# Decoder step with routed experts: the down weights' loads move from ScalarE's queue into SyncE's, and the input turn becomes plain matmuls

## The chip, the cores and the metric

The kernel runs on one core of one Trainium2 chip. The metric is the device time of one execution in microseconds (us); lower is better. TensorE is PE, VectorE DVE, ScalarE ACT, GpSimd POOL, SyncE SP.

## The reference

One layer of a decoder, in float32, for 256 prompt rows and 8 sample rows of width 1024. A combined projection feeds retention and a block-sparse attention over a paged cache; their outputs are gated, merged and added to the input. Then come the experts, which is the part that the change touches: 32 experts of width 256, two chosen for each row.

```python
a = jnp.einsum('bld,edf->blef', h, w_gate)      # (1024 -> 256), 32 experts
u = jnp.einsum('bld,edf->blef', h, w_up)
act = jax.nn.silu(a) * u * combine[..., None]   # combine: two experts a row, else 0
return jnp.einsum('blef,efd->bld', act, w_down) # (256 -> 1024)
```

A last RMS norm gives the result. Each expert's gate and up weights are 1 MiB each (2.097 MB together), its down weights 1 MiB (1.049 MB).

## The kernel before, in words

The program is written engine by engine, with semaphores between the engines. The first 500 us are projection, retention, attention and routing; the rest, from about 511 us, is the expert stage.

*The expert stage.* Expert steps e = 0 to 31 run in order on PE. In step e, PE multiplies the 32 gathered rows of expert e by its gate and up weights (`gate_up`, L1186, counted by semaphore `e_GU`); in even steps it turns the gathered rows of the next pair of experts (`x_tr`, L1173: 8 calls, one for each 128 features, of 64 rows, counted by `e_T`); ACT takes the silu, DVE the product, and PE turns that (`h_tr`, L1199). Experts are summed in groups of four (`quad_down`, L1266, which calls `down`, L1209): in steps 4q + 5 and 4q + 6, for group q, the four experts' hidden rows are multiplied by the first and then the second half of their `w_down` columns. Each half raises `e_D` by one, so group q is done when `e_D` is 2(q + 1). Two matmuls a half add the rows to the accumulators (`quad_half`, L1241). The last group's two halves come after the loop; the second of them waits for a semaphore of its own, `d_last`, and behind it stand the last adds, the final norm and the outputs. POOL gathers the rows of each pair of experts with an indirect DMA, two pairs ahead.

*The weights' buffers.* There are `SETS` = 7 buffers for gate and up weights and 7 for down weights; expert e uses number e % 7. The first seven of each are loaded by SP ahead of the stage or at its start (L459 to L486). From then on SP issues gate and up weights of expert e when PE has done step e - 7's gate and up products (L488 to L490), and ACT issues the down weights: in steps e = 6, 10, ..., 30, after its copies, it calls `next_downs(q)` (L820), which waits for `e_D` of 2(q + 1) and then issues four down loads at once. Of experts 28 to 31 the two column halves are loaded apart (`down_half`, L815): the first half of 28 to 30 is issued with expert 27, that of 31 and all second halves after group 6. After its loop SP waits for all gate and up products and loads the last norm's weights into `gain` (L504).

Of the kernel before, what the change touches and what calls it, by code (L numbers as in the profile page):

```python
# [22 lines left out]
P = 128  # L23
DM = 1024
KT = DM // P
# [9 lines left out]
NE = G * EPG  # L35
DE = 256
FB = DE // P
CAP = 32
# [9 lines left out]
SETS = 7  # L48
# [126 lines left out]
def build(nc, x_prompt, x_sample, cache_k, cache_v, state_ret, page_table, norm_mix, w_in, w_ret_o, w_att_o,  # L175
# [3 lines left out]
    with ctx:  # L179
# [3 lines left out]
        def pb(name, shape):  # L183
            return ctx.enter_context(nc.psum_tensor(name, shape, F32))

        def sem(name):
            return ctx.enter_context(nc.semaphore(name))
# [76 lines left out]
        xg = [rows_b[2 * CAP * i:2 * CAP * (i + 1), :] for i in range(2)]  # L264
# [4 lines left out]
        down_w = [None, None, zflat[:, 4096:6144], hT[:, :, :].rearrange("p a b -> p (a b)")[:, 0:2048],  # L269
                  scr[:, 0:2048], qb_all[:, :, :].rearrange("p a b -> p (a b)"), cst[:, COL["causal"][0]:COL["causal"][0] + 2048]]  # L270
# [47 lines left out]
        zps = [pb(f"zps{i}", [P, 512]) for i in range(2)]  # L318
# [5 lines left out]
        def cc(name, rows=P):  # L324
            a, b = COL[name]
            return cst[0:rows, a:b]

        ident, ones, upper = cc("ident"), cc("ones"), cc("upper")
# [35 lines left out]
        e_T, e_Tc, e_GU, e_sg, e_ac, e_H, e_Hc, e_D, e_Dc = map(sem, (  # L364
            "e_T", "e_Tc", "e_GU", "e_sg", "e_ac", "e_H", "e_Hc", "e_D", "e_Dc"))
        e_pick, e_pickT, e_pickTc, e_S, e_Sc, e_C = map(sem, ("e_pick", "e_pickT", "e_pickTc", "e_S", "e_Sc", "e_C"))
        gu_in = [sem(f"gate_up_in{i}") for i in range(SETS)]
        d_in = [sem(f"down_in{i}") for i in range(SETS)]
        o_w, d_last, past_wait = map(sem, ("o_w", "down_last", "past_wait"))
# [9 lines left out]
        def _(sp):  # L379
# [70 lines left out]
            def gate_up_in(b, e):  # L450
                for a, w in enumerate((w_gate, w_up)):
                    sp.dma_start(gate_up_w[b][:, a, :],
                                 w[0, bass.ds(e, 1)].rearrange("o (p k) f -> p (o k f)", k=KT)).then_inc(gu_in[b], 16)

            def down_in(b, e):
                sp.dma_start(down_w[b].rearrange("p (f n) -> p f n", f=FB),
                             w_down[0, bass.ds(e, 1)].rearrange("o (f p) n -> p (o f) n", p=P)).then_inc(d_in[b], 16)
# [27 lines left out]
            sp.wait_ge(h2_root, 1)  # L485
            down_in(5, 5)  # L486

            for e in range(SETS, NE):  # L488
                sp.wait_ge(e_GU, e + 1 - SETS)
                gate_up_in(e % SETS, e)  # L490

            sp.wait_ge(t_exp, 1)
            extra = sp.value_load(texp_i[0:1, XT:XT + 1], min_val=0, max_val=XT)
# [121 lines left out]
        def _(act):  # L615
# [158 lines left out]
            for k in range(8):  # L774
                m, q = 80 + k, N_ROWS + k
# [21 lines left out]
            def silu(par, n):  # L797
                act.wait_ge(e_GU, n)
                act.activation(hid[par], nps[par][:, 0:64], ACT.Silu).then_inc(e_sg, 1)  # L799

            def h_copy(par, q, i, n, used):
                act.wait_ge(e_H, n)
                if used is not None:
                    act.wait_ge(e_D, used)
                copy(acT[q % 2][:, 64 * i:64 * (i + 1)], nps[par][:, 256:256 + FB * CAP]).then_inc(e_Hc, 1)

            def y_copy(bank, rows, half, n):
                act.wait_ge(e_D, n)
                copy(ysb[rows, 512 * half:512 * (half + 1)], bank[rows, :]).then_inc(e_Dc, 1)

            def down_in(e):
                act.dma_start(down_w[e % SETS].rearrange("p (f n) -> p f n", f=FB),
                              w_down[0, bass.ds(e, 1)].rearrange("o (f p) n -> p (o f) n", p=P)).then_inc(d_in[e % SETS], 16)

            def down_half(e, half, signal):  # L815
                act.dma_start(down_w[e % SETS].rearrange("p (f n) -> p f n", f=FB)[:, :, 512 * half:512 * (half + 1)],
                              w_down[0, bass.ds(e, 1), :, 512 * half:512 * (half + 1)].rearrange("o (f p) n -> p (o f) n", p=P)
                              ).then_inc(signal, 16)

            def next_downs(q):  # L820

                act.wait_ge(e_D, 2 * (q + 1))
                for e in range(4 * q + SETS, min(4 * q + SETS + 4, NE)):
                    if e < NE - 4:
                        down_in(e)
                    else:
                        down_half(e, 0, d_in[e % SETS])
                if 4 * q + SETS + 4 >= NE:
                    for e in range(NE - 4, NE):
                        down_half(e, 1, d_last)  # L830

            def pick_copy(q, rows, n):
                act.wait_ge(e_pickT, n)
                copy(pickT[q % 2][0:rows, :], zps[0][0:rows, 0:T]).then_inc(e_pickTc, 1)

            for e in range(NE):
                silu(e % 2, e + 1)
                if e >= 5 and e % 4 in (1, 2):
                    y_copy(zps[1], slice(0, P), e % 4 - 1, 2 * (e // 4 - 1) + e % 4)
                h_copy(e % 2, e // 4, e % 4, e + 1, 2 * (e // 4 - 1) if e >= 8 else None)  # L840
                if e % 4 == 2:
                    pick_copy(e // 4, P, e // 4 + 1)
                if e % 4 == 2 and e >= 6 and 4 * (e // 4 - 1) + SETS < NE:
                    next_downs(e // 4 - 1)
            for half, bank in enumerate((zps[1], nps[0])):
                y_copy(bank, slice(0, P), half, 2 * NQUAD - 1 + half)
            act.wait_ge(t_exp, 1)
# [29 lines left out]
        def _(pe):  # L877
            pe.wait_ge(s_ident, 16)

            def tr(out, in_, rows):  # L880
                return pe.transpose(out, in_, ident[0:rows, 0:rows])  # L881
# [13 lines left out]
            for t, r in enumerate(ROWS):  # L895
                mm = pe.matmul(bps[:, P * t:P * t + r], st[0:r, 9 + t:10 + t].to_broadcast([r, P]), ident[0:r, 0:r],
                               start=True, stop=True)
# [122 lines left out]
            for m in range(2 * N_IN):  # L1020
# [20 lines left out]
                if m == 63:  # L1041
                    pe.wait_ge(d_N, 1)
                    pe.wait_ge(r_N, 2 * RH)
                    for j in range(2):
                        mm = tr(nps[0][:, P * j:P * (j + 1)], ydec[:, P * j:P * (j + 1)], P)
# [55 lines left out]
            for h in range(AH):  # L1101
                c, hc = h // 4, h % 4
                mm = pe.matmul(mps[:, NB * h:NB * (h + 1)], vo[:, P * hc:P * (hc + 1)], ident[:, 64 * c + h:64 * (c + 1):AH],
                               start=True, stop=True)
# [18 lines left out]
            for n in range(N_O):  # L1123
                for fb in range(2):
                    m = 80 + 2 * n + fb
                    k = 2 * n + fb
# [12 lines left out]
            for t, r in enumerate(ROWS):  # L1139
                mm = tr(bps[0:r, 512 + 64 * t:512 + 64 * t + G + NE], lgs[:, P * t:P * t + r], G + NE)  # L1140
            mm.then_inc(t_log, 1)
            pe.wait_ge(t_oh, 1)
            for t in range(3):
                for u in range(t + 1):
                    lhs = ones[0:ROWS[u], :] if u < t else upper[0:ROWS[u], :]
                    mm = pe.matmul(mps[:, NE * t:NE * (t + 1)], lhs, oh[0:ROWS[u], u, :], start=(u == 0), stop=(u == t))
# [12 lines left out]
            for t, r in enumerate(ROWS):  # L1159
                mm = pe.matmul(mps[0:NE, 512:513], oh[0:r, t, :], ones[0:r, 0:1], start=(t == 0), stop=(t == 2))  # L1160
# [12 lines left out]
            def x_tr(par, x_value, copied, picked, rows):  # L1173

                if copied is not None:
                    pe.wait_ge(e_Tc, copied)
                if picked is not None:
                    pe.wait_ge(e_pickTc, picked)
                pe.wait_ge(x_in2[par], x_value)
                pe.sem_inc(past_wait, 1)  # L1180
                for k in range(KT):
                    at = slice(2 * CAP * par, 2 * CAP * par + rows)
                    mm = pe.transpose(zps[0][:, 2 * CAP * k:2 * CAP * k + rows], xg[par][0:rows, k:DM:KT], ident[at, at])
                mm.then_inc(e_T, 1)

            def gate_up(par, x, b, x_copied, landed):  # L1186
# [43 lines left out]
            def add_rows(t, q, half, rows):  # L1230

                return pe.matmul(accs[t][:, 512 * half:512 * (half + 1)], pickT[q % 2][0:rows, P * t:P * (t + 1)],
                                 ysb[0:rows, 512 * half:512 * (half + 1)], start=False, stop=True, skip_group_check=True)
# [26 lines left out]
            def pair_x(p):  # L1260
                x_tr(p % 2, 16 * (p // 2 + 1), p if p >= 1 else None, (p - 1) // 2 if p >= 3 else None, 2 * CAP)
# [36 lines left out]
            q = NQUAD - 1  # L1298
# [13 lines left out]
            with pe.If(extra > 0):  # L1312
                with pe.Fori(0, XT // 2) as j:
                    for a in range(2):
# [12 lines left out]
                        for half in range(2):  # L1327
                            for t in range(2):
                                mm = add_rows(t, 0, half, CAP)
# [494 lines left out]
```

## Time and profile before

| | us |
|---|---|
| median of 3 runs | 755.34 |
| lowest and highest run | 749.12, 759.85 |
| the profiled execution's own time | 759.85 |
| its span, first to last instruction | 757.9 |
| PE busy | 646.3 (85%) |
| DVE busy | 283.9 (37%) |
| ACT busy | 149.4 (20%) |
| POOL busy | 101.4 (13%) |
| mean granted TensorE clock | 0.931 |

The profile comes from the slowest of the three runs. Its times count from the first instruction. Matmuls are pipelined, so that PE's busy time is not PE at its peak. The granted clock is a share of 2.4 GHz; 0.50 is the level of 1.2 GHz. A row with ACTq or SPq is the issue of a DMA by that engine, and its duration the time of issuing.

### The profile page before, as it was taken

How to read it: one execution, taken by the hardware profiler on the slowest of the kernel's cores; microseconds unless marked ns; L12 is line 12 of the kernel's file. 1: busy time of each engine (PE TensorE's matmuls, PEld its weight loads, DVE VectorE, ACT ScalarE, POOL GpSimd, SP SyncE). 2: the span in 40 equal slices, each digit the busy share in tenths (PEclk: the TensorE clock that was granted, in tenths of full speed). 3: DMA queues.
4: the chain of work that ended last, by engine and by line, in shares of the span. 5: the costliest groups of instructions: out<-in, count | busy, mean ns of one | idle time of the engine just before them, and what ended most of it. 6: DMA issues, size and time to landing. Idle time of an engine off the chain costs nothing.

```text
span 757.9 us, 13519 instructions
## 1 busy us (share of the span) xinstructions
PE 646.3 (85%) x4941; PEld 453.0 (60%) x4941; DVE 283.9 (37%) x1552; ACT 149.4 (20%) x425; POOL 101.4 (13%) x136
## 2 busy tenths in 40 slices
PE   6999999799999499899998999828997947595784
PEld 4888888687888366655433877627654634353441
DVE  3004847978787476610000221344314210111103
ACT  3334224324226113010010000120110101010113
POOL 1455207320000123200000000011000000000000
PEclk9999999899999789899999999957899998897998
DMA  9938998899989688948999889677999999999841
GB/s 307 272 115 293 353 380 269 293 371 378 338 293 360 251 305 287 359 169 313 399 408 380 275 336 419 244 291 255 381 377 398 380 383 400 393 402 392 360 171 67
DMA packets 94901, 242.86 MB, mean 320 GB/s; under 512 B 8834, under 2 KB 54530, under 8 KB 86514
## 3 DMA queue, kind: packets, MB, share of 16 engines
q1 hardware_dynamic: 50162, 167.30, 58.6%
q10 hardware_dynamic: 39088, 57.61, 21.7%
q0 software_dynamic: 5584, 17.08, 6.9%
q8 instruction: 41, 0.67, 0.4%
q14 instruction: 26, 0.21, 0.1%
HBM read 234.88 MB, written 9.11 MB: 322 GB/s over the span
## 4 chain that ended last, share of the span: by engine, by line
PE 63%; DMA 25%; DVE 8%; issue 2%; ACT 1%; SPq 0%; ACTq 0%; DVEq 0%; POOLq 0%
PE zps L910 36%; PE nps L1068 5%; PE nps L1194 4%; PE zps L1217 4%; DMA ring_all<-in_w_down 3%; DMA qb<-in_w_down 3%; DMA out<-rows_a 3%; DMA zatt<-in_w_down 3%; DMA ring_all<-in_w_ret_o 3%; DMA cst<-in_w_down 2%; DMA gain<-v_rows 2%; DMA scr<-in_w_down 2%; PE nps L881 2%; DVE kall L1384 2%; PE zps L881 2%
## 5 line engine op out<-in xcount | busy, mean ns | idle before, releaser
L910 PE MATMUL zps<-hT,ring_all 128*128 128x264 f32 x1152 | 277.4, 397 | 1.6 <-DVE hT L1565 1.0
L910 PEld LDWEIGHTS zps<-hT,ring_all 128*128 128x128 f32 x1152 | 220.5, 196 | 46.9 <-issue 5.2
L1384 DVE CUSTOM_DVE_ANT_0 kall<-kall,qb 128x128 f32<-128x128 f32 x512 | 130.3, 321 | 66.0 <-DMA kall<-in_cache_k 63.1
L589 POOL DMA_INDIRECT rows_b<-h_rows,tidx_i x16 | 15.1, 944 | 358.8 <-DVEq L1653 197.4
L910 PE MATMUL zps<-headT,ring_all 128*128 128x264 f32 x256 | 58.5, 388 | 3.6 <-DMA ring_all<-in_w_ret_o 2.2
L910 PEld LDWEIGHTS zps<-headT,ring_all 128*128 128x128 f32 x256 | 48.2, 190 | 14.7 <-issue 4.7
L1068 PE MATMUL nps<-ring_all,zret 128*64 128x512 f32 x224 | 51.7, 599 | 2.9 <-DMA ring_all<-in_cache_v 2.9
L1727 DVE TENSOR_TENSOR qdT<-qdT,nps 128x64 f32<-128x64 f32 x32 | 7.1, 222 | 111.6 <-ACT qdT L799 111.3
L1384 DVE DVE_READ_ACCUMULATOR2_ANT scores<- 128x1 f32 x512 | 41.5, 81 | 0.0
L1552 DVE TENSOR_TENSOR hT<-zps,zatt 128x264 f32<-128x264 f32 x8 | 3.5, 433 | 93.3 <-PE zps L910 93.1
L1068 PEld LDWEIGHTS nps<-ring_all,zret 128*64 128x64 f32 x224 | 14.7, 136 | 31.9 <-issue 23.2
L1743 DVE TENSOR_TENSOR xs<-xs,zps 8x512 f32<-8x512 f32 x15 | 10.1, 675 | 60.3 <-PE zps L1236 60.3
L799 ACT ACTIVATE qdT<-nps 128x64 f32<-128x64 f32 x32 | 7.2, 224 | 119.4 <-PE nps L1194 112.3
L526 POOL TENSOR_TENSOR zt<-zt,cst 128x264 f32<-128x264 f32 x24 | 18.3, 762 | 89.6 <-ACT zret L680 89.6
L1217 PE MATMUL zps<-qb,scores 128*32 128x512 f32 x32 | 20.0, 760 | 9.9 <-DMA ring_all<-in_w_down 9.9
L633 ACT ACTIVATE zt<-zps 128x264 f32<-128x264 f32 x32 | 12.4, 389 | 80.0 <-PE zps L910 78.3
L1217 PE MATMUL zps<-zatt,scores 128*32 128x512 f32 x36 | 20.5, 699 | 8.4 <-DMA qb<-in_w_down 8.4
L1217 PE MATMUL zps<-cst,scores 128*32 128x512 f32 x32 | 20.0, 761 | 7.5 <-DMA zatt<-in_w_down 7.5
L1205 PEld LDWEIGHTS nps<-cst,qdT 64*64 64x64 f32 x128 | 7.0, 141 | 32.0 <-issue 31.4
L1217 PE MATMUL zps<-ring_all,scores 128*32 128x512 f32 x72 | 24.5, 699 | 1.3 <-issue 0.8
L1194 PE MATMUL nps<-ring_all,gain 128*32 128x128 f32 x640 | 23.8, 295 | 1.4 <-DVE gain L1720 0.9
L1217 PE MATMUL zps<-hT,scores 128*32 128x512 f32 x36 | 20.2, 690 | 4.8 <-DMA cst<-in_w_down 4.8
(365 smaller groups left out, 806.0 us busy)
## 6 DMA issues: line engine op xcount, KB each, us to landing
kall<-in_cache_k SPq DMA_DIRECT2D x64, 512.0 KB, 7.0
ring_all<-in_cache_v SPq DMA_DIRECT2D x56, 512.0 KB, 7.9
ring_all<-in_w_in ACTq DMA_DIRECT2D x26, 1024.0 KB, 10.6
ring_all<-in_w_gate SPq DMA_DIRECT2D x10, 1024.0 KB
ring_all<-in_w_up SPq DMA_DIRECT2D x10, 1024.0 KB
ring_all<-in_w_in SPq DMA_DIRECT2D x6, 1024.0 KB, 13.4
ring_all<-in_w_down ACTq DMA_DIRECT2D x6, 1024.0 KB, 26.5
kall<-in_w_gate SPq DMA_DIRECT2D x5, 1024.0 KB, 21.2
```

The source lines that it names most:

```text
L526: pool.tensor_tensor(zt[m % 2][:, :], zt[m % 2][:, :], cst[:, a:a + T], ALU.mult)
L589: pool.indirect_dma_start(out=rows, out_offset=None, in_=h2_rows, in_offset=bass.IndirectOffsetOnAxis(ap=col, axis=0), bounds_check=T - 1, ...
L633: return act.activation(out, in_, ACT.Copy)
L799: act.activation(hid[par], nps[par][:, 0:64], ACT.Silu).then_inc(e_sg, 1)
L881: return pe.transpose(out, in_, ident[0:rows, 0:rows])
L910: mm = pe.matmul(zps[m % 2][:, 0:T], w[:, k, P * fb:P * (fb + 1)], rhs[:, k, :], start=(k == 0), stop=(k == KT - 1))
L1068: mm = pe.matmul(nps[0][64 * c:64 * (c + 1), :], pw[:, 512 * p + 64 * b:512 * p + 64 * (b + 1)], pages[:, DM * k + 512 * c:DM * k + 512 * ...
L1194: mm = pe.matmul(nps[par][CAP * q:CAP * (q + 1), 0:P].rearrange("p (a f) -> p a f", a=2), x[:, 2 * CAP * k:2 * CAP * k + CAP], w[:, :, k, ...
L1217: mm = pe.matmul(bank[CAP * i:CAP * (i + 1), 0:512], acT[q % 2][:, 64 * i + CAP * f:64 * i + CAP * (f + 1)], down_w[b].rearrange("p (f n) ...
L1384: ins = v.tensor_tensor_reduce(kh, kh, qb[b % 2][:, P * h:P * (h + 1)], 1.0, 0.0, ALU.mult, ALU.add, scores[:, pg, AH * b + h:AH * b + h + 1])
L1727: v.tensor_tensor(hid[par], hid[par], nps[par][:, 64:128], ALU.mult).then_inc(e_ac, 1)
L1743: v.tensor_tensor(at, at, bank[0:NB, :], ALU.add).then_inc(e_Sc, 1)
```

## The change

Two edits. The issue of the down weights goes from ACT to SP, into the loop that issues gate and up weights: down load e follows the gate/up load of e + 4 (up to e = 11), later that of e + 2 (12 to 14 follow number 16), behind the same waits for `e_D` as before, except that both halves of experts 28 to 31 are now issued after `e_D` of 14, the first halves ahead of the second. ACT's functions for it go. And in `x_tr` the transpose by PE becomes a plain float32 matmul against the same identity, on the row tile at 0 or at 64.

```diff
@@ SP, after the first seven loads
+            def next_down(e):
+                sp.wait_ge(e_D, 2 * ((e - SETS) // 4 + 1))
+                down_in(e % SETS, e)
+
+            downs = SETS
             for e in range(SETS, NE):
                 sp.wait_ge(e_GU, e + 1 - SETS)
                 gate_up_in(e % SETS, e)
+                while downs <= min(e - (4 if e < 16 else 2), NE - 5):
+                    next_down(downs)
+                    downs += 1
+            for e in range(downs, NE - 4):
+                next_down(e)
+            sp.wait_ge(e_D, 2 * ((NE - 1 - SETS) // 4 + 1))
+            for half, signals in enumerate((d_in, None)):
+                for e in range(NE - 4, NE):
+                    sp.dma_start(down_w[e % SETS].rearrange("p (f n) -> p f n", f=FB)[:, :, 512 * half:512 * (half + 1)],
+                                 w_down[0, bass.ds(e, 1), :, 512 * half:512 * (half + 1)].rearrange("o (f p) n -> p (o f) n", p=P)
+                                 ).then_inc(signals[e % SETS] if signals else d_last, 16)
@@ ACT
-            def down_in(e):
...
-            def down_half(e, half, signal):
...
-            def next_downs(q):
-
-                act.wait_ge(e_D, 2 * (q + 1))
-                for e in range(4 * q + SETS, min(4 * q + SETS + 4, NE)):
-                    if e < NE - 4:
-                        down_in(e)
-                    else:
-                        down_half(e, 0, d_in[e % SETS])
-                if 4 * q + SETS + 4 >= NE:
-                    for e in range(NE - 4, NE):
-                        down_half(e, 1, d_last)
@@ ACT, in the loop over e
-                if e % 4 == 2 and e >= 6 and 4 * (e // 4 - 1) + SETS < NE:
-                    next_downs(e // 4 - 1)
@@ PE, x_tr
-                    mm = pe.transpose(zps[0][:, 2 * CAP * k:2 * CAP * k + rows], xg[par][0:rows, k:DM:KT], ident[at, at])
+                    mm = pe.matmul(zps[0][:, 2 * CAP * k:2 * CAP * k + rows], xg[par][0:rows, k:DM:KT], ident[at, at],
+                                   start=True, stop=True, tile_position=(2 * CAP * par, 0))
```

## Rows read from the trace of the kernel before

**Rows 1.** The page, busy tenths in 40 slices of 18.9 us.

```profile
PE   6999999799999499899998999828997947595784
...
DMA  9938998899989688948999889677999999999841
```

**Rows 2.** DMA totals: 519-549 (two rows), 549-716, 549-724, 716-731, 731-741 us.

```profile
DMA packets 1738, 11.35 MB, mean 378 GB/s; under 512 B 312, under 2 KB 312, under 8 KB 402
...
q0 software_dynamic: 240, 0.37, 4.7%
...
DMA packets 12545, 65.41 MB, mean 392 GB/s; under 512 B 1447, under 2 KB 1447, under 8 KB 7511
...
DMA packets 13011, 66.45 MB, mean 380 GB/s; under 512 B 1483, under 2 KB 1483, under 8 KB 7966
...
DMA packets 562, 1.26 MB, mean 84 GB/s; under 512 B 36, under 2 KB 36, under 8 KB 549
...
DMA packets 1410, 2.95 MB, mean 295 GB/s; under 512 B 96, under 2 KB 96, under 8 KB 1410
```

**Rows 3.** The chain that ended last: start us, us, what.

```profile
601.95 26.47 DMA ring_all<-in_w_down
...
702.56 17.94 DMA cst<-in_w_down
720.74 3.35 PE zps L1217 x16
...
731.06 9.22 DMA hT<-in_w_down
```

**Rows 4.** Timeline of SP's DMA issues: start us, us, engine, line, operation.

```profile
516.79 0.34 SPq L452 DMA_DIRECT2D ring_all<-in_w_gate  x1
...
545.66 0.33 SPq L452 DMA_DIRECT2D zatt<-in_w_gate  x1
...
681.83 0.43 SPq L452 DMA_DIRECT2D zdec<-in_w_up  x1
733.60 0.33 SPq L504 DMA_DIRECT2D gain<-in_norm_final  x1
```

**Rows 5.** Timeline of ACT, one DMA issue.

```profile
604.30 5.07 ACTq L812 DMA_DIRECT2D scr<-in_w_down  x1
```

**Rows 6.** Waits of SP from 480 us: us in total, times, longest.

```profile
SPq L452 <- PE nps L1194: 164.3, 25, 22.1
```

**Rows 7.** Busy time by window: us, each engine busy (x records), clock, DMA share, GB/s.

```profile
594.10:628.60 34.50, 20.87 (x335) 12.67 (x335) 5.77 (x13) 3.16 (x11) 1.87 (x2) 0.91 1.02 379
...
549.00:716.00 167.00, 129.15 (x1905) 75.68 (x1904) 31.26 (x89) 17.45 (x62) 8.43 (x9) 0.90 1.02 392
```

**Rows 8.** Timeline of PE, steps 6 and 30.

```profile
545.53 1.09 PE L1183 MATMUL zps<-cst,rows_b 64*128 64x64 f32 x8
546.55 0.62 PE L1217 MATMUL zps<-ring_all,scores 128*32 128x512 f32 x2
...
548.41 0.33 PE L1205 MATMUL nps<-cst,qdT 64*64 64x64 f32 x4
...
724.43 1.97 PE L1194 MATMUL nps<-kall,gain 128*32 128x128 f32 x64
```

**Rows 9.** The chain that ended last, at line 1103.

```profile
416.93 1.68 PE mps L1103 x16
```

**Rows 10.** Weight loads of lines 1183 and 1103: duration ns min/median/max, first and last start us.

```profile
L1183 PEld LDWEIGHTS zps<-cst,rows_b x128: 182/203/208, 511.4 to 713.5; 64*128 64x128 f32 x128
...
L1103 PEld LDWEIGHTS mps<-cst,zret x16: 190/192/192, 416.5 to 418.3; 128*128 128x128 f32 x16
```

**Rows 11.** Waits of PE from 510 to 742 us.

```profile
PE zps L1217 <- DMA ring_all<-in_w_down: 9.9, 1, 9.9
```

**Rows 12.** Busy time by window, as in rows 7.

```profile
527.90:531.70 3.80, 3.69 (x65) 3.00 (x65) 0.00 (x0) 0.04 (x1) 0.00 (x0) 0.50 1.04 360
```

**Rows 13.** Timeline of PE, step 3.

```profile
527.95 3.64 PE L1194 MATMUL nps<-zdec,gain 128*32 128x128 f32 x64
```

More of the change, by code:

```diff
@@ L809, in y_copy @@
                 copy(ysb[rows, 512 * half:512 * (half + 1)], bank[rows, :]).then_inc(e_Dc, 1)
-            def down_in(e):
-                act.dma_start(down_w[e % SETS].rearrange("p (f n) -> p f n", f=FB),
-                              w_down[0, bass.ds(e, 1)].rearrange("o (f p) n -> p (o f) n", p=P)).then_inc(d_in[e % SETS], 16)
-            def down_half(e, half, signal):
-                act.dma_start(down_w[e % SETS].rearrange("p (f n) -> p f n", f=FB)[:, :, 512 * half:512 * (half + 1)],
-                              w_down[0, bass.ds(e, 1), :, 512 * half:512 * (half + 1)].rearrange("o (f p) n -> p (o f) n", p=P)
-                              ).then_inc(signal, 16)
-            def next_downs(q):
-                act.wait_ge(e_D, 2 * (q + 1))
-                for e in range(4 * q + SETS, min(4 * q + SETS + 4, NE)):
-                    if e < NE - 4:
-                        down_in(e)
-                    else:
-                        down_half(e, 0, d_in[e % SETS])
-                if 4 * q + SETS + 4 >= NE:
-                    for e in range(NE - 4, NE):
-                        down_half(e, 1, d_last)
             def pick_copy(q, rows, n):
```

## The prediction

> **What bounds the kernel now.** I read the page's slices first [rows 1]: from the 29th slice (530 us) to the 37th the DMA engines are 9 tenths busy or more, while PE is not; in the last three slices they fall to 8, 4 and 1. The byte counts say it more sharply [rows 2]: from 549 to 716 us the core moves 65.41 MB at 392 GB/s; from 716 to 731 us only 1.26 MB; then 2.95 MB from 731 to 741 us. So the expert stage (after about 517 us) is bound by its transfers, and there is one hole of some 15 us near its end. The chain that ended last [rows 3] agrees: in each group of four experts it goes through a transfer of `w_down` (five of 16 to 26 us, of which two stand here), and the last of them was issued at 731.06 and landed at 740.28. Behind it 757.9 - 740.3 = 17.6 us remain, which the change leaves alone. The issues show why the hole exists [rows 3, 4]: SP has issued its last gate and up weights at 681.83, far ahead of need, while ACT issues `w_down` in bunches, each only after the down products of the group before. After 716 us only those bunches are left, and the last one (2.6 MB) has to wait for PE, which itself had waited for expert 27 until 720.74, where the chain passes from the transfer to PE [rows 3]. Bytes left over, nobody allowed to ask for them: that is the hole.
>
> **The change, part by part.**
>
> *The queue.* After it SP issues gate/up and down weights in the order of need. All 21 whole loads and 8 half loads move; SP needs 0.33 to 0.43 us to issue one [rows 4], 29 x 0.43 = 12.5 us, and it stood waiting for PE for 164.3 us of the stage in 25 waits [rows 6], so this costs nothing. ACT loses its 29 issues, one of which blocked it 5.07 us [rows 5]; ACT was busy 17.45 of 167 us [rows 7], PE was waiting for transfers at those places, so I count nothing. In the other direction: SP waits in order. Down load e now waits at the head of SP for e_D, and behind it stand the gate/up load two experts later (up to e = 15: four later) and, at the very end, the load of `gain` (issued at 733.60 before [rows 4]); that one is read only after the last sample add, over 5 us after the last landing, so it keeps its cover.
>
> *Where this opens a new hole.* The first down load, number 7, stands ahead of gate/up 12 and waits for e_D of 2, the end of the down products in expert step 6: they run from 546.55 to 548.41 [rows 8]. Before, SP did not wait for that: gate/up 7 went out at 516.79 and number 13, six further, at 545.66 [rows 4]. So after the change only numbers 7 to 11, 5 x 2.097 = 10.49 MB, are under way, and 0.37 MB of gathered rows [rows 2]. The stretch 519 to 549 moved 11.35 MB [rows 2]; 10.86 MB of it are through 1.2 us before its end, at 547.7. From issue to moving bytes it takes 2.2 us (issue 516.79, bytes from 519 on). Without anything else transfers begin again at 548.4 + 0.2 + 2.2 = 550.8: a new hole of 3.1 us.
>
> *The input turn.* `x_tr` goes from transposes to plain matmuls on 64 rows, 8 calls, 16 times. Before: 8 records between 545.53 and 546.55, 1.02 us [rows 8]. Line 1103 is the nearest row, an f32 matmul against the identity with 128 weight columns: 8 calls leave 16 records and took 1.68 us [rows 9]. Its weights are contiguous, those of `x_tr` step by 8 elements; loads took 192 and 203 ns [rows 10], so the step costs little by itself, but the upper bound from the rows is twice today's turn, 2.04 us. So +0.65 to +1.02 us a turn; I take +0.8. Less than +0.65 has no support but the clock (below). Sixteen turns are 13 us of PE. In the DMA-bound part they are hidden: PE was busy 20.87 of the 34.5 us of one group of four experts [rows 7]. If that cover went, 1.6 us a group would show. Before the first down load it does count: PE is the engine all wait for from 513 to 548, and turns 0, 1, 2, 3 and 4 lie ahead of e_D of 2. The third runs beside the tile counts on DVE and I leave it out: 4 x 0.8 = 3.2 us. SP starts again not at 550.8 but at 554.0. (The start of the stage, gate/up 7, is later by 0.8 us too; that shifts the drain to 548.5 and makes the hole 5.5 us, but not the restart.)
>
> One sentence of the Trainium skill speaks against this edit: the page "TensorE: Matmul & The Clock Gate", section Terms, calls the transpose mode four times faster for FP32. By that a turn would take 4 x 1.02 = 4.1 us. The trace of line 1103 bears out a factor of 2 only. What the factor 4 would make of the time is the third rival.
>
> *After the restart.* From there I see no second hole. Bytes queued ahead of each later wait: e_D of 8, for instance, is waited for behind gate/up 21; when gate/up 18 lands, three down and three gate/up loads are still queued, 9.4 MB or 24 us, and PE needs the products of step 18, some 6 us. Down loads then land just before need and not in bunches; PE idles about 2 us an expert and no more in one piece a group, of which the longest was 9.9 us [rows 11]. The stream runs at the pace of the bytes.
>
> *The sum.* Moved from 519 to 741 us: 11.35 + 65.41 + 1.26 + 2.95 = 80.97 MB; less 0.52 for `gain` and 10.86 before the new hole, 69.59 MB remain after 554.0. At which pace? At the mean of 549 to 716, 392 GB/s, 177.5 us. But a load counts only when its last engine is done, and in the old drain from 716 to 724 the engines ran out one after another (PE got expert 27 only at 720.7 [rows 3]): reckoned to 724, it is 66.45 MB in 175 us, 380 GB/s [rows 2], and 183.1 us. I take the second, as it is the landing that releases PE: last landing at 737.1. At the very end all eight halves wait for e_D of 14; gate/up 30 landed, PE needs gate/up and down products, 1.97 + 1.86 us [rows 8], 0.2 for SP and 2.2 for the first bytes, 6.3 us, while gate/up 31 gives 2.10 MB / 0.392 = 5.3 us. That hole of 1 us falls on the engines that are ahead; I add nothing at 380 and 1 us at 392 GB/s (731.5 + 1 = 732.5). Against 740.3 that is 3.2 us less, with 7.8 as the other end. What goes: a hole of 15 us. What comes: one of 5.5 us at 549, and the straggling of engines, which the old hole hid in part.
>
> The profiled execution took 759.85 us with a span of 757.9; it would be 756.6. It is the slowest of the three; 3.2 us off the median of 755.34 give 752.
>
> **The rivals.**
>
> *More is won (745 us).* From 527.9 us the granted clock was 0.50 (the 1.2 GHz level), after a stretch in which PE did only a turn by transposes and a few short matmuls; gate/up of expert 3, and of expert 4 after it, took 3.64 us [rows 12, 13] against 1.97 [rows 8]. If PE with twice the work in its turns keeps the 2.4 GHz level, 2 x 1.67 = 3.3 us come off the time to e_D of 2, the hole shrinks to 2 us, and with the last landing between the two paces it is at about 730: -10 us. For it: a dearer turn fills some of PE's wait for DVE ahead of expert 3. Against it: it fills only 0.8 us of it.
>
> *It ends on the other side (775 us).* PE falls so far behind that e_D comes later than SP's backlog lasts, and the transfers run dry at each group. At the 1.2 GHz level a gate/up takes 3.64 for 1.97 us. A group of four is about 18.3 us of PE at the high level (20.87 at a mean clock of 0.91 [rows 7]), some 5 us of hand-overs to ACT and DVE, 1.6 of dearer turns: 25 us against 12.6 MB / 0.392 = 32.1 us. With a share s at the low level it is 18.3 x (1 + 0.85 s) + 6.6; it reaches 32.1 at s = 0.46. At s = 0.8 it is 37.3, five groups x 5.2 = 26 us, less the 3 won: +23. For it: gaps now come at every expert. Against it: they are shorter than the 9.9 us of [rows 11]; the stage's clock is 0.90 now [rows 7].
>
> *The turn costs four times (761 us).* +3.1 us a turn, 4 x 3.1 = 12.4 before e_D of 2 instead of 3.2: restart 9.2 us later, last landing at 746.3, +6. For it only the sentence above; against it the two records a call of line 1103.
>
> *The change does not do what it says for the bytes (756 us).* The transfers are what bounds the stage, before and after; if the engines' straggling or the first hole grows by the 3 us that I win, nothing is left.
>
> **How the numbers follow.** Forecast 0.50, more won 0.20, nothing moved 0.14, factor four 0.06, PE behind 0.10. The time is that of the likeliest, 752. Its own spread is 747 to 757; the range takes in most of the first rival and the factor four: 743 to 763. 2% is 15 us, about what a measurement of this kernel can tell from no change. Faster by over 2% needs the whole old hole without the new one: 0.12 (part of the first rival). Slower by over 2%: 0.10. Within 2%: 0.78.
>
> **What would show it.** Right: the stretch from 716 to 731 carries about 390 GB/s; a hole of 3 to 7 us appears just before 555, ended by SP's issue of down load 7, which waited for PE; `x_tr` shows 16 records and 1.7 to 2.0 us; waits of PE for `w_down` of 5 to 10 us are gone, many short ones stand in their place; from the last landing to the end 17 to 18 us. Wrong: no hole near 550 (then the first rival), a hole in each group with PE at clock 0.50 (the second), `x_tr` near 4 us (the third), or a last landing after 740 with the stream unbroken, which would mean that the pace of one queue is lower than the 378 GB/s of 519 to 549, when SP's was the only one with weights [rows 2].

## The result, and the profile after

| | us |
|---|---|
| after, median of 4 runs (769.08 to 775.98) | 773.48 |
| before, median of 4 runs (748.1 to 759.85) | 752.23 |
| ratio, with its 95% interval | 1.0295 [1.0207, 1.0384] |
| the profiled execution's span | 768.3 |

The change makes the kernel slower by 3%, some 21 us. I had forecast 752 us and a range up to 763. A ratio leaves out the slow executions, those more than 1.5% above the fastest of the same kernel (here the one of 759.85 us, which is the profiled one of before), while the medians take in all. The part ahead of the experts, in which nothing was changed, is not equally long in each execution: its first input turn starts at 511.39 us in the profile of before and at 505.77 in that of after, so times in the expert stage are compared from there. So counted, the stage takes 246.5 us before and 262.5 after in these two profiles.

The page of after first, busy tenths in 40 slices of 19.2 us:

```profile
PE   6999999799999588998998999469999999999974
DMA  9948998899989689879999698837599969999981
```

Against [rows 1] PE is at nine tenths from the 28th slice on with no break until the 38th, and the DMA engines have gaps at the 27th to 29th and the 33rd: the roles have changed. PE's busy time went from 646.3 to 694.2 us, by 47.9. Line 1176 holds the turn, which was line 1183 before (duration ns min/median/max, first and last start us; compare [rows 10]):

```profile
L1176 PEld LDWEIGHTS zps<-cst,rows_b x256: 308/332/335, 505.7 to 722.8; 64*128 64x128 f32 x128
L1176 PE MATMUL zps<-cst,rows_b x256: 393/398/494, 505.8 to 722.9; 64*128 64x64 f32 x128
```

Twice as many records, as forecast, but each weight load takes 332 ns where a transpose's took 203. The chain that ended last shows what that makes of a turn, and what follows it (start us, us, what):

```profile
600.86 4.00 PE zps L1176 x16
605.26 3.57 PE nps L1188 x64
608.83 2.52 PE zps L1211 x16
611.61 1.88 PE nps L1188 x64
613.50 4.00 PE zps L1176 x16
617.50 3.38 PE zps L1211 x16
...
700.95 3.96 PE zps L1176 x16
704.91 2.62 PE zps L1211 x16
708.48 21.54 DMA kall<-in_w_up
730.15 1.95 PE nps L1188 x64
732.11 1.75 PE zps L1211 x16
737.45 11.44 DMA hT<-in_w_down
```

From 556 to 708 us the chain stays with PE. A turn takes 3.95 to 4.00 us, and the next gate/up (line 1188) or down products (line 1211) often take 3.4 to 3.6 us instead of 1.9. The windows around such a turn say why (us, busy us of PE, PEld, DVE, ACT, POOL with records, granted clock, DMA share, GB/s):

```profile
611.60:613.50 1.90, 1.90 (x67) 1.70 (x65) 0.00 (x0) 0.54 (x2) 0.00 (x0) 1.00 0.83 239
613.50:617.50 4.00, 4.00 (x20) 3.88 (x24) 0.22 (x1) 0.22 (x1) 0.00 (x0) 0.96 0.03 14
617.50:621.60 4.10, 4.10 (x24) 1.06 (x24) 0.69 (x1) 0.64 (x2) 0.93 (x1) 0.63 0.14 39
549.00:708.00 159.00, 155.18 (x1848) 103.78 (x1840) 29.66 (x86) 16.44 (x57) 9.35 (x10) 0.91 0.91 349
```

During the turn the clock is near full, at its end it falls to the 1.2 GHz level, and most of the down products behind it run there. Yet over the whole profile the low level costs little more than before: sixteen turns of 2.9 us more are 46.4 of the 47.9 us, and the mean granted clock is 0.933 against 0.931. The same windows show transfers at 14 and 39 GB/s: the DMA engines have nothing to do. SP's waits from 500 us (us, times, longest) and its issues tell why:

```profile
SPq L456 <- PE zps L1211: 99.6, 6, 26.4
SPq L452 <- PE nps L1188: 56.7, 10, 25.2
```

```profile
538.41 0.43 SPq L452 DMA_DIRECT2D zret<-in_w_up  x1
556.14 0.38 SPq L456 DMA_DIRECT2D ring_all<-in_w_down  x1
...
566.74 2.77 SPq L452 DMA_DIRECT2D ring_all<-in_w_up  x1
589.78 0.38 SPq L456 DMA_DIRECT2D scr<-in_w_down  x1
...
593.66 0.84 SPq L452 DMA_DIRECT2D zdec<-in_w_up  x1
620.95 0.38 SPq L456 DMA_DIRECT2D ring_all<-in_w_down  x1
```

Down loads 7, 11 and 15 each wait for a late PE, and the gate/up loads behind them wait too; at the first, nothing goes out for 17.3 us after 538.84, and from 548 to 556 us the transfers run at 8 GB/s or less. In bytes (DMA totals of 519 to 549, 549 to 716 and 716 to 731 us; compare [rows 2]):

```profile
DMA packets 1510, 9.65 MB, mean 322 GB/s; under 512 B 291, under 2 KB 291, under 8 KB 381
...
DMA packets 11205, 58.75 MB, mean 352 GB/s; under 512 B 1325, under 2 KB 1325, under 8 KB 6773
...
DMA packets 988, 6.23 MB, mean 415 GB/s; under 512 B 96, under 2 KB 96, under 8 KB 363
```

The stretch 716 to 731, which carried 1.26 MB before, now carries 6.23 MB: the old hole is gone from that place. But 8.4 MB less had been moved by then, although the stage had begun 5.6 us sooner.

### The profile page after: what moved, and what is told of

It reads as the page before. It is cut to its first block, busy times and chain, and to the rows that moved or that the text cites. A ratio compares the mean times of both kernels' runs of the same rounds, so it can differ in the third digit from the quotient of the medians.

```text
span 768.3 us, 13775 instructions
## 1 busy us (share of the span) xinstructions
PE 694.2 (90%) x5069; PEld 501.4 (65%) x5069; DVE 282.8 (37%) x1552; ACT 149.0 (19%) x425; POOL 100.9 (13%) x136
## 3 DMA queue, kind: packets, MB, share of 16 engines
q10 hardware_dynamic: 31200, 31.39, 12.4%
## 4 chain that ended last, share of the span: by engine, by line
PE 73%; DMA 15%; DVE 7%; ACT 2%; issue 2%; SPq 1%; ACTq 0%; DVEq 0%; POOLq 0%
PE zps L903 34%; PE nps L1188 8%; PE zps L1176 8%; PE nps L1061 5%; PE zps L1211 4%; DVE kall L1378 3%; DMA kall<-in_w_up 3%; DMA out<-rows_a 3%; DMA ring_all<-in_w_ret_o 3%; DMA gain<-v_rows 2%; PE nps L874 2%; PE bps L1226 2%; DMA hT<-in_w_down 1%; PE zps L874 1%; PE zps L1230 1%
## 5 line engine op out<-in xcount | busy, mean ns | idle before, releaser
L903 PE MATMUL zps<-hT,ring_all 128*128 128x264 f32 x1152 | 273.7, 393 | 1.6 <-DVE hT L1559 1.0
L903 PEld LDWEIGHTS zps<-hT,ring_all 128*128 128x128 f32 x1152 | 217.9, 193 | 45.3 <-issue 4.8
L1176 PE MATMUL zps<-cst,rows_b 64*128 64x64 f32 x256 | 64.6, 407 | 5.1 <-DMA rows_b<-h_rows,tidx_i 5.1
L1176 PEld LDWEIGHTS zps<-cst,rows_b 64*128 64x128 f32 x256 | 62.1, 331 | 8.5 <-issue 8.5
L1714 DVE TENSOR_TENSOR gain<-zps,fT 128x512 f32<-128x512 f32 x16 | 11.1, 691 | 54.2 <-PE zps L1176 54.2
L1211 PE MATMUL zps<-ring_all,scores 128*32 128x512 f32 x72 | 27.7, 741 | 0.8 <-DVE xs L1737 0.8
L649 ACT ACTIVATE zt<-zps 128x264 f32<-128x264 f32 x32 | 12.4, 388 | 80.7 <-PE zps L903 78.8
L1188 PEld LDWEIGHTS nps<-ring_all,gain 128*32 128x32 f32 x640 | 21.0, 127 | 4.5 <-issue 2.4
## 6 DMA issues: line engine op xcount, KB each, us to landing
ring_all<-in_w_up SPq DMA_DIRECT2D x10, 1024.0 KB, 17.7
ring_all<-in_w_in SPq DMA_DIRECT2D x6, 1024.0 KB, 13.2
```

Of the source, the lines that this page charges most:

```text
L649: return act.activation(out, in_, ACT.Copy)
L903: mm = pe.matmul(zps[m % 2][:, 0:T], w[:, k, P * fb:P * (fb + 1)], rhs[:, k, :], start=(k == 0), stop=(k == KT - 1))
L1176: mm = pe.matmul(zps[0][:, 2 * CAP * k:2 * CAP * k + rows], xg[par][0:rows, k:DM:KT], ident[at, at], start=True, stop=True, tile_position= ...
L1188: mm = pe.matmul(nps[par][CAP * q:CAP * (q + 1), 0:P].rearrange("p (a f) -> p a f", a=2), x[:, 2 * CAP * k:2 * CAP * k + CAP], w[:, :, k, ...
L1211: mm = pe.matmul(bank[CAP * i:CAP * (i + 1), 0:512], acT[q % 2][:, 64 * i + CAP * f:64 * i + CAP * (f + 1)], down_w[b].rearrange("p (f n) ...
L1714: v.tensor_tensor(xgT[par].rearrange("p (k s) -> p k s", k=KT)[:, :, 0:rows], zps[0][:, :].rearrange("p (k s) -> p k s", k=KT)[:, :, 0:row ...
```

## The experiments

All ratios are to the kernel before, timed on the same chip in the same group, with 95% intervals. Intervals are wide beside some differences; where they overlap I say so.

**First group: which of the two edits costs.** e1_queue_only is the changed kernel with

```diff
-mm = pe.matmul(..., xg[par][0:rows, k:DM:KT], ident[at, at], start=True, stop=True, tile_position=...)
+mm = pe.transpose(..., xg[par][0:rows, k:DM:KT], ident[at, at])
```

> The down weights' loads on SP as after the change, the input turn by transposes as before. Theory (the turn is what costs): a turn is 1.03 us again instead of 3.95, PE reaches e_D of 2 at about 548.5 instead of 556, the first hole is 3 to 4 us instead of about 10, no second hole near 611, and the time is 745 to 753, ratio to before 0.985 to 1.00. Rival (SP's in-order waits cost by themselves): holes of 5 us or more stay near 550, 611 and 731, ratio 1.01 or more.

Measured: 750.69 us, ratio 0.9962 [0.9928, 0.9997]. Faster, if little, and within 2%; the queue by itself is not what costs. PE was busy 119.46 of 151 us and the transfers ran at 394 GB/s:

```profile
549.00:700.00 151.00, 119.46 (x1751) 71.83 (x1743) 31.02 (x88) 16.36 (x57) 8.41 (x9) 0.93 1.02 394
```

e2_turn_only is the kernel before with the plain turn, the opposite edit.

> The plain f32 turn in the kernel before, down weights on ACT as before. Theory (the turn is what costs): each of the 16 turns takes 3.95 us, PE's span from expert step 7 to 29 grows where PE was the last to arrive, and the time is 8 to 20 us above before, ratio 1.01 to 1.03. Rival (the turn is hidden behind the transfers, and the queue costs): ratio below 1.005, because gate and up loads run ahead here.

Measured: 766.34 us, ratio 1.0194 [1.0131, 1.0256]. The turn alone costs 14.6 us. The first theory holds for both.

**What makes the plain turn dear.** e3_plain_contig is e2_turn_only with

```diff
-xg[par][0:rows, k:DM:KT]
+xg[par][0:rows, P * k:P * (k + 1)]
```

> As e2_turn_only, but the 128 weight columns of each turn are contiguous (features in another order, so the experts get permuted features; the amount of work is the same). Theory A (the step of 8 elements in the weights' read is what makes a plain f32 load dear): weight load 190 to 200 ns instead of 332, a turn 1.7 us. Theory B (plain f32 on a 64-row tile costs four times a transpose whatever the step): a turn stays at 3.5 to 4.1 us.

One run: 753.76 us, and the weight loads (same columns as above):

```profile
L1183 PEld LDWEIGHTS zps<-cst,rows_b x256: 182/188/330, 502.4 to 714.1; 64*128 64x128 f32 x128
```

The load falls from 332 to 188 ns; a turn took 1.93 us where the clock was high (I had written 1.7) and 3.66 us in the first, at the low one. Theory A holds, if 0.2 us above its figure: the step of 8 elements is what doubles the plain turn. e4_transpose_contig makes the same edit in the kernel before, with the transposes kept.

> The kernel before, transposes kept, but with 128 contiguous weight columns in each turn (features permuted; the amount of work is the same). If the step of 8 elements costs in itself, a weight load falls from 203 ns to about 138 ns as line 881's, and a turn from 1.02 to about 0.6 us. If the step costs only in the plain f32 form, both stay as they are.

One run, 751.91 us; the second line is a turn in the chain that ended last:

```profile
L1183 PEld LDWEIGHTS zps<-cst,rows_b x128: 134/139/221, 503.7 to 702.2; 64*128 64x128 f32 x128
...
548.02 0.64 PE zps L1183 x8
```

Transposes pay for the step too, 203 against 139 ns and 1.03 against 0.64 us a turn, as the first of the two expectations said. So the four durations are 139 and 203 ns for a transpose's load, contiguous and strided, and 188 and 332 ns for each of the two loads of a plain f32 call. Form against form, a plain turn costs 3.8 times a turn by transposes with the step (3.95 and 1.03 us) and 3.0 times without it (1.93 and 0.64).

**The change at the cost I had given it.** e9_after_contig is the changed kernel with the same edit of the columns: what is dear about the turn is gone, what I had reckoned with is left.

> The changed kernel, but the 128 weight columns of the turn are contiguous, which permutes the features that reach the experts; the amount of work is the same. This is the change at the cost that my prediction gave the turn (about +0.9 us). If the turn's cost is the only step that failed, the ratio is 0.993 to 1.003 and PE is no longer busy without a break from 556 to 708; if the queue edit was mis-sized too, 1.01 or more.

Measured: 753.54 us, ratio 1.0022 [0.9985, 1.0059]. PE busy 134.50 of 159 us instead of 155.18. The ratio lies in the range for "the turn's cost is the only step that failed". My forecast of 0.996 lies below that interval by 0.003; against e1's 0.9962 it is 0.006, or 4.5 us, for sixteen turns of 1.9 us instead of 1.0.

**Is it PE's time, or the plain form?** e15_four_transposes is e1_queue_only, e16_contig_twice is e9_after_contig, with

```diff
-for k in range(KT):
+for k in [*range(KT)] * 4:      # e15; e16: * 2
```

> The down weights on SP as after the change, the turn by transposes, but each turn's 8 transposes done 4 times over, so that it takes 4 x 1.03 = 4.1 us in the old form. If PE's time for the turn is the cause, the ratio is that of the changed kernel, 1.025 to 1.035. If the plain form costs in another way, it stays below 1.015.

> The changed kernel, the plain turn with contiguous weight columns done twice over (features permuted; the turn is 2 x 1.93 = 3.9 us, as long as the strided plain one). If the fall of the clock goes with the plain form: down products right after a turn at 3.4 us, ratio 1.02 to 1.035. If it goes with the slow strided loads: down products after a turn at 1.9 us, ratio 1.01 to 1.02, the level of e15_four_transposes.

Measured: e15 763.19 us, 1.0142 [1.0075, 1.0209], a turn at 3.68 to 3.77 us; e16 769.86 us, 1.0226 [1.0153, 1.03], a turn at 3.71 us where the clock is full. Neither has the strided plain turn, and both are clearly slower than their single-turn versions (0.9962 and 1.0022). e15's ratio is just below 1.015, the mark for "the plain form costs in another way", with an interval that reaches beyond it; the changed kernel gave 1.022 [1.0156, 1.0284] in the same group (e13 below). e16 lies in its first range. The clock falls after long turns in both, as in this chain of e16:

```profile
586.38 3.71 PE zps L1176 x32
590.10 2.94 PE zps L1211 x16
```

and in e15 at 610.10, where the down products took 3.27 us. So the fall does not belong to the plain form, though e15 has it after fewer turns.

The profiles show where the time goes. The table counts from the start of the first turn (us; one profiled execution each, and two repeats of the changed kernel took 266.1 and 266.4 us in the whole stage against its 262.5, so differences of 4 us in the last column mean nothing):

| | to the issue of down load 7 | from there to the first of the eight halves | from there to the end | whole stage |
|---|---|---|---|---|
| e1_queue_only | 37.2 | 170.7 | 32.0 | 239.8 |
| e9_after_contig | 43.8 | 171.4 | 33.6 | 248.8 |
| e15_four_transposes | 48.4 | 175.9 | 33.5 | 257.8 |
| after | 50.4 | 177.7 | 34.4 | 262.5 |
| e16_contig_twice | 56.2 | 175.3 | 33.8 | 265.3 |

The rows behind it, first turn (start us, us, what) and the two issues, for e1, after, e15 and e16:

```profile
504.06 1.12 PE zps L1176 x8
541.25 0.38 SPq L456 DMA_DIRECT2D ring_all<-in_w_down  x1
711.93 0.89 SPq L504 DMA_DIRECT2D ring_all<-in_w_down  x2
...
505.77 4.05 PE zps L1176 x16
733.88 0.38 SPq L504 DMA_DIRECT2D ring_all<-in_w_down  x1
...
503.02 3.77 PE zps L1176 x32
551.39 0.38 SPq L456 DMA_DIRECT2D ring_all<-in_w_down  x1
...
504.24 7.07 PE zps L1176 x32
560.42 0.38 SPq L456 DMA_DIRECT2D ring_all<-in_w_down  x1
```

Of the 22.7 us between e1 and after, 13.2 arise before the first down load, where five turns lie and PE is the engine waited for. The eleven turns behind it are 32 us more of PE and show as 7.0. e15, with turns of 3.7 us in the old form, has 18.0 of the 22.7 us (of 26.6, if the slowest repeat is taken): most of the cost is the turn's time on PE, whatever its form. Whether something of the form remains beyond that is not shown. The 7.5 us between e16 and e15 lie before the first down load too (7.8). There the first turn runs at a granted clock of 0.50 in both, and takes 7.07 us in e16 and 3.77 in e15; a contiguous plain turn is nearly twice as long at the low level (3.66 against 1.93 us), a turn by transposes is not (1.12 against 1.03).

**The order of SP's loads.** e5_queue_late_first is e1_queue_only, e7_after_late_first the changed kernel, with

```diff
-while downs <= min(e - (4 if e < 16 else 2), NE - 5):
+while downs <= min(e - (6 if e < 14 else 4 if e < 16 else 2), NE - 5):
```

> As e1_queue_only, but SP takes down loads 7 to 10 only after gate/up 13 and 14, so that no wait for e_D of 2 stands ahead of gate/up 12 and 13. Theory (the head-of-line wait makes the first hole): the hole near 548 is gone, and the time is 2 to 5 us below e1_queue_only. Rival (the hole there is made good later by the backlog): within 1 us of e1_queue_only.

> The changed kernel, plain turn included, but down loads 7 to 10 come behind gate/up 13 and 14 in SP's order, so the first head-of-line wait is gone. Interaction theory: the hole before 556 shrinks to what the turn alone leaves (as in e2_turn_only), and 5 to 10 us come back, ratio 1.015 to 1.022. Rival (PE alone sets the pace from 556 to 708, whatever SP does before): within 2 us of the changed kernel, as PE would only wait elsewhere.

Measured: e5 748.2 us, 0.9962 [0.9921, 1.0002], the ratio of e1; e7 772.61 us, 1.0298 [1.0231, 1.0365], that of the changed kernel in its group. The rival fits both, as far as intervals of 3 to 5 us either way allow: SP's order at the first hole is not what costs. With the cheap turn the backlog makes the hole good. With the dear turn PE reaches `e_D` of 2 late in either order.

e6_after_again repeats the changed kernel in that group, e13_after_pair and e14_turn_pair time it beside the turn alone.

> The changed kernel once more, beside the three others of this group on one chip. Additive theory (the turn's cost and the queue's gain simply add, as e2_turn_only's +1.9% and e1_queue_only's -0.4%): ratio 1.01 to 1.02. Interaction theory (SP's in-order waits pass PE's lateness on to the transfers, so both together are dearer than the turn alone): ratio 1.025 to 1.035.

> The changed kernel, beside the turn alone. If together they cost more than the turn alone: 1.025 to 1.033 here and 5 us or more above e14_turn_pair. If the difference was that of groups of runs: within 3 us of e14_turn_pair.

> The plain turn in the kernel before (as e2_turn_only), beside the changed kernel. If the excess is real: 1.017 to 1.022. If not: 1.025 or more.

Measured: e6 1.0296 [1.0207, 1.0384]; e13 771.25 us, 1.022 [1.0156, 1.0284]; e14 767.71 us, 1.0199 [1.0148, 1.025]. Side by side the two lie 3.5 us apart, between the two marks I had set (3 and 5), with overlapping intervals. e10_after_lag6 is the changed kernel with `min(e - 6, NE - 5)`, which lets no gate/up load wait behind a down load that is not yet due.

> The changed kernel with the dear turn, but every down load follows the gate/up load six experts later instead of two to four, so that SP never holds back a gate/up load that is already allowed while it waits for e_D. Theory (what both edits together cost beyond the turn alone is SP's waits for e_D of a late PE standing ahead of gate/up loads, as at 707.5 us where gate/up 30 went out 24 us later than with the turn alone): ratio 1.012 to 1.022, the level of e2_turn_only, and SP's wait at the down loads falls from 99.6 us to under 30. Rival (the excess has nothing to do with the order): 1.025 to 1.035 again.

Measured: 772.73 us, 1.0268 [1.0236, 1.0301]. SP's wait at down loads fell to 40.5 us (not under 30), the time did not fall. So the interaction of the edits, which I believed in after the first two groups, is not shown; if there is an excess over the turn alone, it is not this order. The profiles say the same: the stage takes 262.5, 266.1 and 266.4 us with both edits and 262.0 and 264.0 with the turn alone.

**The end of the stage.** e1's last landing came after a hole that I had not reckoned with. DMA slices of 0.4 us from 700 to 716 us in e1_queue_only:

```profile
GB/s 430 471 389 410 451 410 399 410 492 369 369 451 369 328 410 410 348 287 266 246 164 225 205 143 123 61 61 41 61 20 20 0 36 220 276 338 374 364 410 394
```

It begins to fall at 706.5, is near zero at 712 and rises again at 713.2, after the issue at 711.93. e8_queue_tail fills part of it (in its repeat e12 the same slices fall to 102 GB/s and not to 0): on top of e5,

```diff
-sp.wait_ge(e_D, 2 * ((NE - 1 - SETS) // 4 + 1))
 for half, signals in enumerate((d_in, None)):
     for e in range(NE - 4, NE):
+        if half == 0 and e in (NE - 4, NE - 1):
+            sp.wait_ge(e_D, 2 * ((e - SETS) // 4 + 1))
```

> Transposes, late first down loads (as e5_queue_late_first), and at the end the first halves of 28 to 30 are issued after e_D of 12 as in the kernel before, right behind gate/up 31; only the first half of 31 and the second halves wait for e_D of 14. Theory (the hole at the end of e1 and e5 costs what it looks like, 3 to 5 us): last landing 3 us earlier, ratio 0.988 to 0.993. Rival (the last landing is set by the slowest DMA engine): no more than 1 us below e5_queue_late_first, ratio 0.994 to 0.998.

> e8_queue_tail once more, beside e11_tail_lag6 on one chip. It should repeat: ratio 0.982 to 0.992. If the hole at the end was not what it won, it falls back to e5's 0.996.

Measured: e8 741.79 us, 0.9859 [0.9794, 0.9924]; e12 745.05 us, 0.9894 [0.9858, 0.993]. This is the fastest version, and its intervals lie below 1, by less than 2%. Against e5's 0.9962 that is 0.0068 to 0.0103, or 5 to 8 us, with intervals that overlap a little. The profiles show less: the stage takes 238.8 (e8) and 238.7 us (e12) against 239.8 (e1) and 241.9 (e5), which is 1 to 3 us. So a gain at the last wait is likely, and its size is open. e11_tail_lag6 has the lag of six again:

> e8_queue_tail (transposes) with the same six-expert lag for all down loads. Theory (with the cheap turn PE is never late enough for the order to matter, but down weights that arrive after more gate/up loads hold PE): 0.985 to 0.998. Rival (the earlier order costs e8 something): below 0.985.

Measured: 752.14 us, 0.998 [0.9947, 1.0014], at the upper end of what I expected, 7 us above e12, and the intervals do not meet. The order of need is what the queue edit wins by: with late down weights the gain is gone.

## Why the prediction was wrong

*The step that failed: the turn's size, and with it the term of 3.2 us before the first down load.* I put a turn at +0.8 us, with +1.02 as the upper bound "from the rows". It was +2.9 (1.03 to 3.95). The bound was no bound: I doubled today's turn for two records a call, and dismissed the stride by comparing 203 ns (strided, transpose) with 192 ns (contiguous, plain), two rows that differ in both things at once. e3 and e4 separate them. In my sum the turn counts only ahead of `e_D` of 2, as 4 x 0.8 = 3.2 us; measured, down load 7 went out 13.2 us later after the first turn than in e1. Even the cheap plain turn of e9 cost 6.6 us there, where its first one, at the low clock, took 3.66 us: the term was too small at the price I had given the turn, too.

The Trainium skill's sentence on the transpose mode ("TensorE: Matmul & The Clock Gate", Terms: four times faster for FP32) gave 4.1 us. The trace comes near it with the step, 3.95 us against 1.03, a factor of 3.8; without the step it is 1.93 against 0.64 (e3, e4), a factor of 3.0. The two records a call of line 1103, which I had taken for a factor of 2, were no measure of it.

*The rival that held this had the first part right and the rest too low.* I gave "the turn costs four times" 761 us, with 12.4 us for the turns before the first down load, where 13.2 were measured (from five turns, not four, less what a higher clock gave back between them), and hid all the others behind the transfers. A group of four has two turns, +5.8 us. With the 20.87 us of [rows 7] and the 5 us of hand-overs that I had used myself, PE then needs 31.7 us a group against 32.1 of transfers: no cover is left for more time at the low clock. In after, two groups took 31.2 and 30.9 us, PE busy nearly throughout, with a mean clock of 0.83:

```profile
586.30:617.50 31.20, 30.49 (x355) 20.20 (x359) 6.30 (x20) 3.15 (x11) 1.87 (x2) 0.83 0.86 323
617.50:648.40 30.90, 30.19 (x355) 20.13 (x359) 4.64 (x10) 3.15 (x11) 1.87 (x2) 0.83 0.89 338
```

That pace is about that of the transfers, so that they can't win back what was lost before 556 us, and the eleven turns still show 7.0 us. The cover had to be reckoned again with the rival's own price.

*My rival "PE falls behind" (775 us, 0.10) described part of what happened*: PE late, SP waiting at the down loads, transfers dry at 14 GB/s, products at the low clock. That its time is near the measured one is luck. It had 26 us from five groups of 37.3 us each, and the groups took 31; more than half of the loss came before the first down load, which it charged with 3.2 us. *The rival "more is won"* was right in one detail: with the long turn, gate/up of expert 4 ran at the high clock (1.89 us at 536.10, before 3.57 us at 532.76); that is 1.7 us, and the turns cost far more.

*The queue's own steps.* That the old hole fills came out: 6.23 MB instead of 1.26 in 716 to 731. So did the tail of 17.6 us behind the last landing, in e1 (17.7, from 726.2 to 743.9); in after it is 19.4 us (748.9 to 768.3). The new hole came too, but down load 7 went out 50.4 us after the first turn, where my sum has 40.4 (548.4 + 3.2 + 0.2 less 511.4). With transposes the edit gave 2 to 3 us (e1). Mis-sized is also the step on the last wait: "gate/up 31 gives 5.3 us" of cover. PE got number 30 at 708.20 in e1, when the rate had been falling since 706.5, so most of number 31 had moved already: from 708.2 to 713.2 only some 0.43 MB came, 1.1 us at 392 GB/s. The chain behind it, 5.0 us from there to the first new bytes, was almost uncovered. I had seen the straggling in the old drain and used it for the pace, not for this cover.

Open stays whether both edits together cost more than the turn alone (1.0295, 1.0296 and 1.022 against 1.0194 and 1.0199), whether the plain form costs something beyond its time on PE (e15 against after), what lowers the clock after some long turns and not after others, and how much the last wait is worth.

## What to carry to other kernels

Bound a new form of an operation by rows that differ from it in one thing at a time; a comparison across two differences can cancel. And when a term grows fourfold in a rival, ask anew whether what hid it still does: here the turn was nearly free at 1 us, and at 4 it used up what hid it. Reckon apart the stretch in which nothing hides the engine: five of sixteen turns brought 13.2 of 22.7 us. A queue that issues in the order of need is worth having (with late down weights its gain was gone), and its last wait needs a cover that is still there when the last engine of the load before is done.

## What the runs showed of the hardware that I had not expected

A 128-column f32 weight load on 64 rows took 139 ns (transpose, contiguous), 203 ns (transpose, step of 8 elements), 188 ns (plain, contiguous) and 332 ns (plain, step of 8), and a plain call needs two. At a granted clock of 0.50 a contiguous plain turn took 3.66 us instead of 1.93, while a strided plain turn took 4.05 instead of 3.95 and a strided turn by transposes 1.12 instead of 1.03. After turns of 3.7 to 4 us the granted clock often fell from 2.4 to 1.2 GHz though PE had not paused (in after 1.00 from 611.60 on, 0.96 in the turn, 0.63 behind it); after turns of 1.0 to 1.9 us, in e1 and e9, the down products behind them took 1.85 to 1.90 us, those of the high level.
